# Reordered copies, masks and fillers in an S5 and attention encoder with experts

### What does this kernel compute?

```
def reference(x, p, ...):
    for i in range(DEPTH):                       # DEPTH = 2
        h = _rmsnorm(x, norm_mix[i])
        if i % 2 == 0: x = x + _s5_mixer(h, ...)
        else:          x = x + _nat_mixer(h, ...)
        x = x + _hier_moe(_rmsnorm(x, norm_ffn[i]), ...)
        gate = sigmoid(_rmsnorm(x, norm_ple[i]) @ ple_w_gate[i])
        x = x + gate * (p[i] @ ple_w_proj[i])

def _s5_mixer(h, ...):
    u = h @ w_in;  y = d_skip * u
    for direction in (forward, backward):
        lam_bar = exp(lam * dt);  b_bar = ((lam_bar - 1) / lam) * b
        states = scan(states * lam_bar + b_bar @ u)
        y = y + real(c @ states)
    val, gate = split(gelu(y) @ w_out)
    return val * sigmoid(gate)

def _nat_mixer(h, ...):
    q, k, v = h @ w_qkv;  q, k = rmsnorm(q), rmsnorm(k)
    s = q . k / 8 + bias, for keys in a window of rows and columns
    return (softmax(s) @ v) @ w_o
```

### What was edited?

Six edits. (1) The bias loads of attention are issued together before the four `qk_pow`, instead of one before each. (2) The second token half of the transposed S5 input is copied from PSUM by VectorE, not ScalarE. (3) ScalarE's `probT_evict(i - 2)` comes after `softmax_exp(i)`. (4) VectorE does all rotation products before the first mask, and the masks 2 to 6 move one place later among the scans. (5) The output banks are set to zero by two matmuls of a zero row, and the outputs add to that; the wait for two masks ahead of the first output becomes a wait for one. (6) Of the fillers, four before the T blocks become two, and four before the GLU go.

```
             pool.wait_ge(S("windows_set"), 256)
-            def bias_load(j):
+            for j in range(4):
...
             for w in range(4):
-                bias_load(w)
                 qk_pow(w)
...
-            norm_evict(s5hT, 0)
-            norm_evict(s5hT, 1)
+            norm_evict(s5hT)
...
             for i in range(HPAIRS + 2):
-                if i >= 2:
-                    probT_evict(i - 2)
                 if i < HPAIRS:
                     softmax_exp(i)
                 if i == 0:
                     qkv_evict(5)
+                if i >= 2:
+                    probT_evict(i - 2)
...
+            def norm_evict(dst):
+                for kq in range(2):
+                    ve.wait_ge(S("h_T2"), kq + 1)
+                    ve.tensor_copy(by_row(dst[:, 4 * kq:4 * kq + 4, :])[:, :, 1],
+                                   PS[:, NB + 2 + kq, :].rearrange("p (k c r) -> p k c r", k=4, r=ROWS))\
+                        .then_inc(S("hT_d"), 1)
...
             link(tt(pwP[:, 1, 1], pw[:, 4], pw[:, 5], ALU.mult))
+            norm_evict(s5hT)
...
             tt(mr, vr, C_, ALU.mult)
             link(tt(ta, vi, S_, ALU.mult))
+            tt(mi, vi, C_, ALU.mult)
+            link(tt(tb, vr, S_, ALU.mult))
+            tt(mr, mr, ta, ALU.add)
+            link(tt(mi, mi, tb, ALU.subtract))
             ve.wait_ge(S("sum_ready"), 8)
             mask_T(0)
-            tt(mi, vi, C_, ALU.mult)
-            link(tt(tb, vr, S_, ALU.mult))
             mask_T(1)
-            tt(mr, mr, ta, ALU.add)
-            link(tt(mi, mi, tb, ALU.subtract))
...
-            mask_T(2)
             for m, q in ((0, 2), (1, 3)):
...
-                mask_T(3 + 2 * m)
+                mask_T(2 + 2 * m)
...
-                mask_T(4 + 2 * m)
+                mask_T(3 + 2 * m)
             tt(mr, qr, C_, ALU.mult).then_inc(S("S_ready"), 1)
+            mask_T(6)
             stt(ta, qi, -1.0, S_, ALU.mult, ALU.mult).then_inc(S("S_ready"), 1)
             mask_T(7)
...
-                pe.wait_ge(S("hT_a"), 4)
+                pe.wait_ge(S("hT_a"), 2)
+                pe.wait_ge(S("hT_d"), 2)
...
-                pe.wait_ge(S("T0_ready"), max(b + 1, 2))
+                pe.wait_ge(S("T0_ready"), b + 1)
...
-            keep_busy(4)
+            keep_busy(2)
...
+                if n == 2:
+
+                    pe.wait_ge(S("consts"), 1)
+                    for k in range(2):
+                        mm(PS[:, 6 + k, :].rearrange("p (b n) -> p b n", b=4), zrow[:, :], bc(ones[0:1, :], 1, 4),
+                           start=True, stop=False)
...
-            keep_busy(4, 4)
             arrived(pe, IT["w_out"][0])
```

More of the change, by code:

```diff
@@ L296, in program @@
         quarter = at("quarter", [P, 1], F32, O1 + 3936)
+        zrow = at("zrow", [1, P], F32, A_S + 5632)
         pw = at("pw", [P, 7, SG, L], F32, O1 + 4096)
@@ L616, in _ @@
             link(pool.memset(quarter[:, :], TURN / 4))
+            link(pool.memset(zrow[:, :], 0.0))
             pool.memset(mhalf[:, :], -0.5).then_inc(S("consts"), 1)
@@ L710, in _ @@
             pool.wait_ge(S("windows_set"), 256)
-            def bias_load(j):
+            for j in range(4):
                 t, s_ = divmod(j, 2)
                 ca, cb = ((8, QB), (0, QB), (0, QB), (0, 9))[j]
-                spans = [(ca, cb, QB * j - WC // 2 - BAND_AT[j] + ca)]
-                if j in (0, 3):
-                    spans.append(((0, 8, WC + 1), (9, QB, WC + 9))[j // 3])
+                kstart = QB * j - WC // 2 - BAND_AT[j] + ca
                 for rq in range(ROWS):
[L718 to L721, removed]
+                    row = (WR - 1 - rq) * BAND
+                    for c0, c1, v0 in ((ca, cb, kstart), ((0, 8, WC + 1), None, None, (9, QB, WC + 9))[j] or (0, 0, 0)):
+                        if c1 > c0:
+                            src = bass.AP(bias_d.tensor, v0 * HR * BAND + row,
+                                          [[HR * BAND, c1 - c0], [(2 * WR - 1) * BAND, NH], [1, KB]])
+                            pool.dma_start(bias_rows(t, s_, rq, c0, c1), src).then_inc(S("bias_loaded"), 16)
             for w in range(4):
-                bias_load(w)
                 qk_pow(w)
@@ L795, in dense_hi @@
                 ins.then_inc(S("dense_hi"), 1)
-            def norm_evict(dst, t):
+            def norm_evict(dst):
                 for kq in range(2):
-                    ac.wait_ge(S("h_T2" if t else "h_T"), kq + 1)
-                    ac.activation(by_row(dst[:, 4 * kq:4 * kq + 4, :])[:, :, t],
-                                  PS[:, NB + 2 * t + kq, :].rearrange("p (k c r) -> p k c r", k=4, r=ROWS),
+                    ac.wait_ge(S("h_T"), kq + 1)
+                    ac.activation(by_row(dst[:, 4 * kq:4 * kq + 4, :])[:, :, 0],
+                                  PS[:, NB + kq, :].rearrange("p (k c r) -> p k c r", k=4, r=ROWS),
                                   ACT.Copy).then_inc(S("hT_a"), 1)
@@ L1798, in _, with outputs @@
             inputs_T(3)
-            def outputs(b, lhs, rhs, first, last):
+            def outputs(b, lhs, rhs, last):
                 for j in range(4):
@@ L1804, in outputs @@
                     ins = mm(PS[NC_ * j:NC_ * j + NC_, 6 + b // 4, P * (b % 4):P * (b % 4) + P], lhs(j, b), rhs(g),
-                             start=first, stop=last and b % 4 == 3)
+                             start=False, stop=last and b % 4 == 3)
                 if last and b % 4 == 3:
@@ L1809, in outputs_now @@
             def outputs_now(b):
-                pe.wait_ge(S("T0_ready"), max(b + 1, 2))
+                pe.wait_ge(S("T0_ready"), b + 1)
                 pe.wait_ge(S("T1_ready"), b + 1)
                 for d in range(2):
-                    outputs(b, lambda j, b_: us[:, 8 * j + b_, :], lambda g: s5T[d][:, g, :], (b % 4, d) == (0, 0), False)
+                    outputs(b, lambda j, b_: us[:, 8 * j + b_, :], lambda g: s5T[d][:, g, :], False)
             pe.wait_ge(S("WT_ready"), 16)
             pe.wait_ge(S("consts"), 1)
-            keep_busy(4)
+            keep_busy(2)
             pe.wait_ge(S("prod_ready"), 8)
@@ L1840, in _ @@
                     outputs(b, lambda j, b_: sc[n][:, 4 * b_ + j, :],
-                            lambda g: s5V[:, w // 2, g].rearrange("p l h -> p (l h)"), False, w == 3)
+                            lambda g: s5V[:, w // 2, g].rearrange("p l h -> p (l h)"), w == 3)
             pe.wait_ge(S("ys_part"), 2)
```

### What did one profiled run look like?

The page is one execution under the profiler, slowest core; times in us unless marked ns, Lnnn a source line. Parts: engine busy times, 40 slices in busy tenths (PEclk is TensorE's granted clock), DMA queues, the critical chain, the costliest instruction groups (busy, mean ns, idle before and its releaser), DMA issues.

```text
span 804.2 us, 10809 instructions
## 1 busy us (share of the span) xinstructions
PE 738.9 (92%) x4097; PEld 398.5 (50%) x4097; DVE 409.4 (51%) x913; ACT 277.6 (35%) x521; POOL 115.5 (14%) x116
## 2 busy tenths in 40 slices
PE   4877799799999999899999998989999999988996
PEld 3656655533443433334788875554333434333465
DVE  6998732743433334223776768354434334334164
ACT  6351143432212222214665746325222121212163
POOL 6696410010000000000215621001000000000000
PEclk8989999999999999999999999999999999999999
DMA  8055187799999999999548756595999999999901
GB/s 280 33 140 118 15 336 292 314 311 416 423 421 420 423 420 420 422 418 392 161 165 259 225 179 228 229 399 182 411 421 421 421 421 421 420 422 421 401 24 52
DMA packets 68845, 247.20 MB, mean 307 GB/s; under 512 B 22756, under 2 KB 24344, under 8 KB 45880
## 3 DMA queue, kind: packets, MB, share of 16 engines
q1 hardware_dynamic: 66760, 243.14, 77.5%
q0 software_dynamic: 2032, 3.35, 1.9%
HBM read 242.85 MB, written 3.06 MB: 306 GB/s over the span
## 4 chain that ended last, share of the span: by engine, by line
PE 79%; DVE 11%; POOL 4%; issue 3%; ACT 1%; DMA 1%; SPq 0%; DVEq 0%
PE PS L1913 28%; PE PS L1941 14%; PE PS L1706 14%; PE PS L1951 7%; PE PS L2172 4%; PE PS L1868 3%; POOL s5V L657 2%; PE PS L1883 2%; POOL s5W L657 2%; PE PS L1924 1%; PE PS L1804 1%; PE PS L1973 1%; DMA x<-in_x 1%; PE PS L1688 1%; DVE ringr L1130 1%
## 5 line engine op out<-in xcount | busy, mean ns | idle before, releaser
L1913 PE MATMUL PS<-ring,xw 128*64 128x512 f32 x1024 | 230.7, 603 | 16.5 <-issue 14.1
L1913 PEld LDWEIGHTS PS<-ring,xw 128*64 128x64 f32 x1024 | 78.9, 139 | 163.8 <-issue 163.2
L1941 PE MATMUL PS<-ring,actT 128*64 128x512 f32 x512 | 116.9, 598 | 1.2 <-DVE actT L1421 0.6
L1421 DVE COPY actT<-PS 128x256 f32<-128x256 f32 x32 | 13.6, 425 | 173.6 <-PE PS L1924 173.6
L938 ACT ACTIVATE ohi<-PS 128x512 fp32r<-128x512 f32 x64 | 38.3, 598 | 144.3 <-PE PS L1941 144.3
L621 POOL TENSOR_TENSOR rstd<-ms,mhalf 128x2 f32<-128x2 f32 x6 | 4.3, 710 | 568.8 <-DVE ms L1105 562.7
L1435 DVE TENSOR_TENSOR olo<-PS,ohi 128x512 fp32r<-128x512 f32 x64 | 44.3, 692 | 81.7 <-ACT ohi L938 81.6
L930 ACT ACTIVATE act<-PS,wslot 128x256 f32<-128x256 f32 x32 | 15.2, 475 | 178.5 <-PE PS L1913 178.5
L1404 DVE SCALAR_TENSOR_TENSOR act<-rows,pid 128x256 f32<-128x256 f32 x128 | 61.9, 484 | 14.1 <-DMA rows<-rows_d 10.7
L1941 PEld LDWEIGHTS PS<-ring,actT 128*64 128x64 f32 x512 | 34.3, 136 | 66.2 <-issue 66.0
L1706 PE MATMUL PS<-ringr,hTh 128*128 128x512 f32 x160 | 63.2, 395 | 1.7 <-DVE hTl L1120 1.7
(11 more groups left out here) (325 smaller groups left out, 948.8 us busy)
## 6 DMA issues: line engine op xcount, KB each, us to landing
ring<-in_moe_w_down SPq DMA_DIRECT2D x64, 1024.0 KB, 22.3
ring<-in_moe_w_gate SPq DMA_DIRECT2D x56, 1024.0 KB
ring<-in_moe_w_up SPq DMA_DIRECT2D x56, 1024.0 KB
ring<-in_nat_w_qkv SPq DMA_DIRECT2D x6, 2048.0 KB
ring<-in_ple_w_gate SPq DMA_DIRECT2D x4, 2048.0 KB
ring<-in_s_w_out SPq DMA_DIRECT2D x2, 2048.0 KB
ring<-in_moe_w_gate SPq DMA_DIRECT2D x16, 256.0 KB, 6.9
ring<-in_moe_w_up SPq DMA_DIRECT2D x16, 256.0 KB, 7.5
```

The lines of the kernel that those rows point to most:

```text
L1913: ins = mm(PS[CAP * h_:CAP * h_ + CAP, 0, :].rearrange("p (u f) -> p u f", u=2), xw[:, p % 2, k, CAP * h_:CAP * h_ + CAP], wv[h_][:, k], s ...
L1941: ins = mm(PS[CAP * h_:CAP * h_ + CAP, 2 + n, :], actT[:, k, CAP * h_:CAP * h_ + CAP], wd[h_][:, k, 512 * n:512 * n + 512], start=k == 0, ...
```

### How long did it take before?

| what | value |
|---|---|
| median of three runs | 805.94 us (805.45 to 808.0) |
| profiled execution | 805.94 us |
| its span | 804.2 us |
| PE busy | 738.9 us (92%) |
| VectorE (DVE) busy | 409.4 us (51%) |
| ScalarE (ACT) busy | 277.6 us (35%) |
| GpSimd (POOL) busy | 115.5 us (14%) |
| chain that ended last | PE 79%, DVE 11%, POOL 4%, issue 3% |

### What happened to the run time?

The kernel now needs 1.4% more time.

The changed kernel takes 817.19 us (median of four runs, 817.14 to 818.16), the kernel before 806.17 us beside it (median of four runs): ratio 1.0136, 95% interval 1.0117 to 1.0154. It is slower by about 11 us; the profiled executions, whose spans are 804.2 and 816.8 us, differ by 12.6.

The account below looks back on a forecast made before the run. The S5 start was taken as one dependent chain (VectorE, GpSimd's sums, VectorE, TensorE), each microsecond there counting at the end. Terms -1.6 - 1.1 + 1.4 + 1.8 = +0.5 us gave 806.4 us, range 802.5 to 810.0.

Parts of the forecast that it names:

- The earlier bias loads: Attention layer: the bias loads, issued earlier, should be off the path; no time was given for them.
- The later `probT` copy: Attention: ScalarE copies behind the exponentials, so the following transposes wait about 1.3 us, some tenths in later rounds; plus 1.8 us.
- The rotation products: S5 start: they fill VectorE's 2.43 us idle before the first mask; minus 2.9 us, net minus 1.6 with the copies.
- The copies of half the transposed input on VectorE: S5 start, just ahead of the b products: two copies at 0.69 us push the chain back about 1.3 us.
- The last mask block's idle: S5 outputs: reordered masks shorten TensorE's 2.84 us idle and the 1.85 us halved-clock cost; weighted 0.6, minus 1.1 us.
- Without filler the GLU: Ahead of the GLU: TensorE idles about 4 us, the halved clock costs about 1.85 us; at 0.75, plus 1.4 us.
- The zeroing matmuls: S5 part: the matmuls that zero the output banks should be off the path; no time was given for them.

### Why was the prediction wrong?

The forecast was 806.4 us, no change, from four terms: -1.6 us ahead of the scans (1.3 lost to copies, 2.9 won by rotation products), -1.1 in the output matmuls, +1.4 ahead of the GLU and +1.8 in attention. Measured were 817.19 against 806.17 us. **The main cause is the attention layer**: with the order of its bias loads and the place of ScalarE's copy of the transposed probabilities (`probT`) put back, the kernel took 811.1 us (ratio 1.0057 in place of 1.0136), 6.4 of 11 us. With both put back, the late masks were worth another 3.5 to 4.2 us and the missing filler ahead of the GLU 2.0 to 2.7, the latter within the spread of the runs; with all four put back the kernel took 805.17 us, ratio 0.998.

- **The earlier bias loads were put off the path, at no cost: wrong, the largest single miss.** With them alone put back the kernel took 812.91 us, by the ratios 4.5 us less; the stretch that they lengthen took 2.5 to 4.2 us more in five profiles. They sit in GpSimd's list ahead of the first of four small powers by whose results q and k are scaled, 24 issues in 13.97 us, so this power ran at 444.05 us, 3.5 after its input. VectorE, in order, stood 3.80 us for it, and TensorE 2.19 us for the weights that VectorE splits. The rows to read were there, in the trace of the kernel before:

```profile
422.69 4.80 POOL L721 DMA_DIRECT2D bias<-bias_d  x8
...
433.24 3.36 POOL L706 TENSOR_TENSOR qrs<-qms,mhalf 128x16 f32<-128x16 f32 x1 [5.75 <-DVE qms L1569]
```

  GpSimd idled 5.75 us ahead of its first power and 2.38 ahead of the second. That was slack for loads placed between the powers, not for all of them ahead of the first: 16 more loads at 0.58 us are 9.3 us, and less the 5.75 us of idle time they leave the 3.5 us by which the power came late. The Trainium skill's DMA: Bandwidth & Descriptors, section SWDGE vs HWDGE vs iDMA, says that for a transfer issued from GpSimd it is code on GpSimd that computes the descriptors. The trace agrees that GpSimd's time goes into it, 0.58 us for each load.
- **The later `probT` copy, forecast at 1.8 us: right mechanism, too small.** Attention took 53.6 us in place of 49.7, and 50.5 with the copy alone put back; the kernel then took 813.67 us, 2.9 less by the ratios. Forecast were 1.3 us once and some tenths a round. The first wait was sized well: the delayed transposes idled 2.69 us in place of 1.25. What the forecast lacked is what came behind it: the clock averaged 0.67 in the next 4 us, where it was 1.00 before, and the chain went through ScalarE in three rounds.
- **The rotation products were to fill VectorE's idle time and win 2.9 us: the gain came and was given back.** Counted from the first `h` operation, the scans began 3.0 us earlier. (The forecast named only the 2.43 us of idle time, which is less than its own 2.9; the third mask, 0.69 us, also went behind the first scan.) But the products now stand ahead of the first mask, which frees the PSUM bank for TensorE's third block. TensorE idled 4.61 us, its clock fell to 0.50, and 32 matmuls took 3.79 us in place of 2.06; the fourth mask then waited 4.88 us for TensorE. The step that failed is that only VectorE's own work was counted, not who waits for its first result. The masks put back are worth 3.5 to 4.2 us in the whole, with the zeroing in place.
- **The copies of half the transposed input on VectorE were to push the chain back by 1.3 us: not seen.** They took 1.92 us, yet GpSimd's last sum ended at 69.7 us in place of 70.1: a later subtraction on VectorE took 1.00 us and not 2.74, and 0.36 us came from an earlier start. From the first `h` operation to that last sum both kernels took 56.9 us.
- **The last mask block's idle was to shrink and the clock to hold in the outputs, for 1.1 us: right, a little small.** The output matmuls took 7.67 us in place of 9.34 in the changed kernel, and 7.66 or 7.67 in all seven profiles with the late masks; with the old masks put back it was 7.67, 9.19 and 9.31.
- **Without filler the GLU was to start at the halved clock, for 1.4 us: right in its stage, a little small.** The first 24 matmuls took 12.26 us in place of 10.54, with a granted clock of 0.50 at 114 to 116 us; the whole times put it at 2.0 to 2.7 us, with overlapping intervals. The Trainium skill's TensorE: Matmul & The Clock Gate, section Part 1: The HAM clock gate, says that the gate knows two levels, and that the number of slow matmuls of one kernel differs from run to run. The trace agrees: 0.50 or 1.00 wherever it is steady, and 12.26 to 13.57 us for the same 24 matmuls in the seven profiles without filler.
- **The zeroing matmuls were put off the path: on the path in the trace, without a shown cost in the whole.** They stood on the chain of waits with 3.7 us. Without them the S5 part took 88.4 us in one profile, against 90.7 to 93.9 in six profiles with them and the same late masks; but the whole time, 816.35 us, lay within the interval of the change.

Three things stay open. The filler put back alone gave 31.0 us in the GLU but 819.6 us in all, while with the attention edits put back the time came out 2.7 us lower with it. The masks put back alone measured 816.51 us with a spread of 6.5 us; their price rests on the two comparisons with attention put back. And the late masks and the zeroing were not put back together, so how they share the loss in the S5 part rests on stage times.

### What carries over to other kernels?

Before an operation is moved ahead in an in-order list, look at what it is put in front of, and follow the first thing that waits for that; here 14 us of loads that nobody needed yet cost about 4 us through one small power. Work moved into an engine's idle time can still cost if it goes ahead of a result that another engine waits for. An idle time opened on TensorE is to be priced twice, as the wait and as the slow matmuls behind it (here 4.61 us and then 3.79 us in place of 2.06), and a stage that got shorter proves its worth only in the whole time.

### What did the hardware show that was not expected?

The clock can fall while TensorE is busy. With the old mask order put back alone, it fell behind the zeroing matmuls, which have one row of weights, with no idle time of TensorE between 74 and 80 us (stretches of this kernel, columns as above):

```profile
74.00:76.00 2.00, 2.00 (x18) 0.97 (x18) 2.00 (x2) 0.00 (x0) 0.07 (x1) 0.86 1.02 422
76.00:78.00 2.00, 2.00 (x23) 1.64 (x16) 1.77 (x7) 0.00 (x0) 0.00 (x0) 0.50 1.24 284
78.00:80.00 2.00, 2.00 (x38) 1.77 (x34) 1.96 (x2) 0.34 (x1) 0.00 (x0) 0.79 1.92 64
```

In the changed kernel, where the zeroing ran at the lowered clock, the block behind it (at 81.99) was still slow, 8.4 us after TensorE had gone back to work; without the zeroing the block at 79.17 took 2.26 us. In eight of the nine profiles with the zeroing the block behind it took 3.19 to 3.79 us. That the zeroing keeps the clock down is what these profiles suggest; the ninth, with the bias loads put back, does not show it (2.06 us for the block behind it).

Nor does such a fall need the zeroing. With the attention edits and the GLU filler put back, TensorE was busy from 109 to 116 us without a break, first with 64 small transposes and then with the fillers, 128x512 each, and the granted clock went from 1.00 (110 to 111 us) to 0.50 (112 to 115 us). Before the change the same sequence kept 1.00. What sets it off is not shown.
